# Moving the weight-residue subtractions and one sum of squares from VectorE to GpSimd

## The edit

The subtraction for `w_lo` goes from VectorE's program to GpSimd's, for all 190 granules. Before the three norms of `x`, GpSimd adds seven of the eight squared tiles (m = 0 to 6) into `sumsq`, and TensorE sums `sumsq` and the eighth tile. In the first output projection, the load of its second unit's weights moves behind the wait for that projection's start and behind two adaLN loads. Every other `unit_low` and `take_low` in VectorE's program is removed in the same way as in the lines shown.

```diff
@@ SyncE
-            load_unit(sp, n + 2, w_even_out, 256)
             sp.wait_ge(unit_done, U["out0"])
             for j in range(4):
-                if 0 < j < 3:
-                    load_unit(sp, n + 2 * j + 2, w_even_out, 256 * j + 256)
+                if j:
+                    load_unit(sp, n + 2 * j, w_even_out, 256 * j)
                 load_ada(sp, 4 + 2 * j, 0, 12 + 2 * j)
                 load_ada(sp, 5 + 2 * j, 0, 13 + 2 * j)
@@ TensorE, norm_x
-                column_sums(u, [lambda j, m=m: sq[:, m % 2, j * P:(j + 1) * P] for m in range(KD)], tokens // P,
-                            lambda m: pe.wait_ge(sq_ready, KD * norm + m + 1), sq_used)
+                waits = ((sq_used, 6 * (norm + 1)), (sq_ready, KD * (norm + 1)))
+                column_sums(u, [lambda j: sumsq[:, j * P:(j + 1) * P], lambda j: sq[:, 1, j * P:(j + 1) * P]], tokens // P,
+                            lambda m: pe.wait_ge(*waits[m]), None)
@@ ScalarE, square_x
-                        act.wait_ge(sq_used, (KD - 1) * norm + m - 1)
+                        act.wait_ge(sq_used, 6 * norm + max(1, m - 2))
@@ VectorE
-            def take_low(n, i=0):
-
-                if n < N_GRANULES:
-                    dve.wait_ge(high, n + 1 + 4 * i)
-                    vt(w_lo[:, n % 4], raw[:, n % 2], w_hi[:, n % 4].bitcast(F32), ALU.subtract).then_inc(low, 1)
-
-            def unit_low(n, i=0):
-
-                take_low(n, i)
-                take_low(n + 1, i)
-
...
-            conv_tile(0, {2: 6, 13: 8, 24: 10, 30: 12})
+            conv_tile(0)
+            ada_sums(U["conv"] + 2, 2)
+            conv_tile(1)
+            ada_sums(None, 3, dst=ada_acc_c)
             psum_read(dve, U["conv"] + 3)
             gate_inputs(2)
-            ada_sums(U["conv"] + 2, 2)
-            unit_low(14)
-            conv_tile(1, {11: 16, 23: 18})
-            ada_sums(None, 3, dst=ada_acc_c)
-            unit_low(20)
@@ GpSimd
+            def take_low(n, i=0):
+
+                pool.wait_ge(high, n + 1 + 4 * i)
+                nc.gpsimd.tensor_tensor(w_lo[:, n % 4], raw[:, n % 2], w_hi[:, n % 4].bitcast(F32), ALU.subtract).then_inc(low, 1)
+
+            def take_lows(first, turns):
+
+                with pool.Fori(0, turns) as i:
+                    for j in range(4):
+                        take_low(first + j, i)
+
+            def sum_squares(norm, tokens):
+
+                for m in range(1, KD - 1):
+                    pool.wait_ge(sq_ready, KD * norm + m + 1)
+                    if m > 1:
+                        pool.wait_ge(sq_used, 6 * norm + m - 1)
+                    one = sq[:, 0, 0:tokens] if m == 1 else sumsq[:, 0:tokens]
+                    nc.gpsimd.tensor_tensor(sumsq[:, 0:tokens], one, sq[:, m % 2, 0:tokens], ALU.add).then_inc(sq_used, 1)
...
+            take_low(0)
+            take_low(1)
             pool.wait_ge(h_ready, KD)
             nc.gpsimd.memset(conv_u[:, :, :], 0.0).then_inc(sem("conv_zero"), 1)
+
+            n = G["conv"] + 2
+            take_lows(n, 2)
+            take_low(n + 8)
+            take_low(n + 9)
+            take_lows(n + 10, 4)
...
+            take_lows(G["out0"] + 2, 2)
+            sum_squares(0, T)
+            take_lows(G["up00"] + 2, 17)
+            sum_squares(1, T)
+            take_lows(G["in1"] + 2, 3)
+            take_lows(G["out1"] + 2, 2)
+            sum_squares(2, LAT)
+            take_lows(G["up10"] + 2, 16)
+            take_low(N_GRANULES - 2)
+            take_low(N_GRANULES - 1)
```

More of the change, by code:

```diff
@@ L1327, in give_back, with normed @@
                 nc.vector.tensor_copy(mark[:, u % 2:u % 2 + 1], acc[:, u % 2, 0, 0:1]).then_inc(set_free[u % 2], units)
-            def normed(u, use, stage, tokens, l, comp, units=1, second_low=None):
+            def normed(u, use, stage, tokens, l, comp, units=1):
                 psum_full(dve, u)
@@ L1351, in normed @@
                         low_part(m - 1)
-                    if m == 1 and second_low is not None:
-                        take_low(second_low)
                 low_part(KD - 1)
@@ L1403, in add_squares, with y_units @@
                 ins.then_inc(sem("ysq_used"), 1)
-            def y_units(first, n, norm, tokens, add, adas=None):
-                unit_low(n + 2)
+            def y_units(first, norm, tokens, add, adas=None):
                 if adas:
@@ L1412, in y_units @@
                         y_unit(first + j, slice(2 * j, 2 * j + 2), tokens, add, adas=adas[j] if adas else 0)
-                        if j < 2:
-                            unit_low(n + 2 * j + 4)
                         if adas:
                             ada_sums(first + j + 1, 6 + 2 * j, pairs=2)
-                        if j == 2:
-                            unit_low(n + 8)
                         add_squares(norm, 2 * j, tokens)
@@ L1439, in _ @@
                     to_diagonals(diag0, st[:, 1], NT, diag_ready)
-            take_low(0)
             u = U["ada"]
@@ L1449, in _ @@
             sd.wait()
-            normed(U["n0"], 0, 0, T, 0, 0, units=2, second_low=1)
-            unit_low(2)
+            normed(U["n0"], 0, 0, T, 0, 0, units=2)
             ada_sums(None, 0, pairs=2)
-            unit_low(4)
             taps_len = LAT + HALF + CTX
@@ L1461, in gate_inputs, with conv_tile @@
                 last.then_inc(sem("sig_used"), 1)
-            def conv_tile(t, lows):
+            def conv_tile(t):
                 dve.wait_ge(sem("sig_used"), t // 2 + 1)
@@ L1475, in conv_tile @@
                     sd.done(ins)
-                    if w in lows:
-                        unit_low(lows[w])
                 sd.wait()
@@ L1516, in _ @@
             nc.vector.tensor_scalar(r8[2], r8[2], -1.0, None, ALU.mult).then_inc(sem("rows_ready"), 1)
-            unit_low(22)
-            conv_tile(2, {9: 24, 23: 26})
-            conv_tile(3, {})
+            conv_tile(2)
+            conv_tile(3)
             nc.vector.tensor_copy(mark[:, 2:3], ident[:, 0:1]).then_inc(sem("conv_done"), 1)
@@ L1637, in ffn @@
                         sd.loop(i, 5 if l else 5 + 2 * 14)
-                        u, n = U[f"up{l}{g}"], G[f"up{l}{g}"]
-                        unit_low(n + 2, i)
+                        u = U[f"up{l}{g}"]
                         if not l:
@@ L1660, in ffn @@
                         u += 1
-                        unit_low(n + 4, i)
                         if not l:
@@ L1677, in ffn @@
                     adas += size
-                    first, n = U[f"down{l}{g}"], G[f"down{l}{g}"]
+                    first = U[f"down{l}{g}"]
                     if g == len(FFN_GROUPS) - 1:
-                        y_units(first, n, norm + 1, tokens, True)
+                        y_units(first, norm + 1, tokens, True)
                     else:
@@ L1686, in ffn @@
                             for j in range(2):
-                                unit_low(n + 2 * j + 2, i)
                                 if carry[j]:
@@ L1697, in ffn @@
                 residual(U[f"n{2 + 3 * l}"] + 1, l, 5, tokens)
-            y_units(U["out0"], G["out0"], 0, T, False, adas=(3, 4, 5, 6))
+            y_units(U["out0"], 0, T, False, adas=(3, 4, 5, 6))
             ffn(0, 0, T, 3, 2)
@@ L1705, in _ @@
             normed(U["n3"] + 1, 2, 3, T, 1, 0)
-            n = G["in1"]
-            unit_low(n + 2)
             nc.vector.memset(poolw[:, :, :], 0.0).then_inc(sem("poolw_zero"), 1)
@@ L1713, in _ @@
             sd.done(nc.vector.tensor_copy(pu[:, :, 8:8 + LAT], inb[:, 0:2, :]))
-            unit_low(n + 4)
             sd.wait()
@@ L1752, in rotary @@
                 psum_read(dve, u)
-            unit_low(n + 6)
-            unit_low(n + 8)
-            unit_low(n + 10)
             head_means(U["qst"], slice(0, NL * N_Q))
@@ L1766, in _ @@
             nc.vector.tensor_copy(mark[:, 6:7], ident[:, 0:1]).then_inc(sem("pool_float"), 1)
-            unit_low(n + 12)
             head_means(U["kst"], slice(NL * N_Q, 36))
@@ L1822, in _ @@
             nc.vector.tensor_copy(mark[:, 8:9], ident[:, 0:1]).then_inc(set_free[1], 1)
-            y_units(U["out1"], G["out1"], 2, LAT, False)
+            y_units(U["out1"], 2, LAT, False)
             ffn(1, 2, LAT, 8, 5)
```

## The program it belongs to

```python
for l in range(DEPTH):                                   # DEPTH = 2
    need_ctx = l < DEPTH - 1
    mod = jnp.split((silu_c @ ada_w[l] + ada_b[l])[:, None, :], 6, axis=-1)
    mod_c = jnp.split(silu_cc @ ada_w[l] + ada_b[l], 6, axis=-1)
    h = modulate(rms_norm(x, mix_pre_g[l]), mod[0], mod[1])
    hc = modulate(rms_norm(xc, mix_pre_g[l]), mod_c[0], mod_c[1])
    y, yc = even_mixer(...) if l % 2 == 0 else odd_mixer(...)   # h @ w_in, mix, concat @ w_out
    x = x + mod[2] * rms_norm(y, mix_post_g[l])
    h = modulate(rms_norm(x, ffn_pre_g[l]), mod[3], mod[4])
    x = x + mod[5] * rms_norm(conv_ffn(h, ffn_w_in[l], ffn_conv_w[l], ffn_w_out[l]), ffn_post_g[l])
    if need_ctx:                                         # the same for the context tokens
        xc = xc + mod_c[2] * rms_norm(yc, mix_post_g[l])
        hc = modulate(rms_norm(xc, ffn_pre_g[l]), mod_c[3], mod_c[4])
        xc = xc + mod_c[5] * rms_norm(conv_ffn(hc, ...), ffn_post_g[l])
```

## Baseline

| | before |
|---|---|
| median of 3 runs | 1907.61 us |
| profiled execution, its own time | 1907.61 us |
| its span | 1905.9 us |
| granted TensorE clock, mean | 0.942 |
| TensorE busy | 1771.0 us (93%) |
| VectorE busy | 1149.3 us (60%) |
| ScalarE busy | 558.5 us (29%) |
| GpSimd busy | 32.6 us (2%) |
| chain that ended last | TensorE 79%, VectorE 13%, ScalarE 3%, DMA 2%, issue 2% |

### Its profile

How to read it: one execution, slowest core, us unless ns; L and a number is a source line. 1 busy time by engine, 2 the same in 40 slices (tenths; PEclk the granted TensorE clock), 3 DMA queues, 4 the chain that set the end, 5 groups by cost and what they waited for, 6 DMA issues and landing times.

```text
span 1905.9 us, 25175 instructions
## 1 busy us (share of the span) xinstructions
PE 1771.0 (93%) x9614; PEld 1501.2 (79%) x9614; DVE 1149.3 (60%) x1899; ACT 558.5 (29%) x786; POOL 32.6 (2%) x68
## 2 busy tenths in 40 slices
PE   5899996777998999999999999999899999999997
PEld 3688875556897888888888888887587878888885
DVE  4787986455856776676755764542884555344344
ACT  3323222652123332123212222231232343222232
POOL 0000000220000000000000000000000000000000
PEclk9899996798987999999999999798999899999997
DMA  8232200012411334433332421040002033233321
GB/s 293 67 89 90 66 25 33 17 39 89 139 61 45 99 121 132 133 100 121 124 119 67 132 74 59 1 135 23 0 1 74 16 110 99 85 103 97 93 81 61
DMA packets 156405, 157.80 MB, mean 83 GB/s; under 512 B 9442, under 2 KB 153506, under 8 KB 156330
## 3 DMA queue, kind: packets, MB, share of 16 engines
q1 hardware_dynamic: 155760, 156.55, 25.8%
q10 hardware_dynamic: 570, 0.22, 0.0%
HBM read 154.63 MB, written 2.12 MB: 82 GB/s over the span
## 4 chain that ended last, share of the span: by engine, by line
PE 79%; DVE 13%; ACT 3%; DMA 2%; issue 2%; POOL 0%; ACTq 0%; SPq 0%; DVEq 0%
PE acc L463 60%; PE acc L518 3%; PE acc L498 3%; DVE conv_u L1474 3%; PE acc L829 2%; PE acc L476 2%; PE acc L808 2%; PE acc L672 1%; DVE tbuf L1344 1%; PE acc L489 1%; DVE h_lo L1336 1%; DVE ada_acc L1266 1%; DVE w_lo L1247 1%; PE acc L650 1%; PE acc L510 1%
## 5 line engine op out<-in xcount | busy, mean ns | idle before, releaser
L463 PE MATMUL acc<-h_hi,w_hi 128*128 128x512 f32 x1744 | 520.0, 357 | 18.4 <-DVE h_lo L1336 8.3
L463 PE MATMUL acc<-h_hi,w_lo 128*128 128x512 f32 x1744 | 516.9, 355 | 0.0
L463 PE MATMUL acc<-h_lo,w_hi 128*128 128x512 f32 x1744 | 515.3, 354 | 0.0
L463 PEld LDWEIGHTS acc<-h_hi,w_hi 128*128 128x128 f32 x1744 | 287.9, 191 | 69.4 <-issue 9.0
L463 PEld LDWEIGHTS acc<-h_lo,w_hi 128*128 128x128 f32 x1744 | 286.2, 191 | 47.1
L463 PEld LDWEIGHTS acc<-h_hi,w_lo 128*128 128x128 f32 x1744 | 286.2, 190 | 46.8
L1247 DVE TENSOR_TENSOR w_lo<-raw,w_hi 128x1024 fp32r<-128x1024 f32 x190 | 225.7, 1224 | 90.3 <-ACT w_hi L855 89.8
L855 ACT ACTIVATE w_hi<-raw 128x1024 fp32r<-128x1024 f32 x190 | 193.2, 1053 | 186.8 <-PE acc L463 97.5
L1266 DVE SCALAR_TENSOR_TENSOR ada_acc<-ada_w,cond,ada_acc 128x256 f32<-128x256 f32 x476 | 194.3, 479 | 1.6
L463 PE MATMUL acc<-hid_hi,w_hi 128*128 128x512 f32 (+1 forms) x528 | 160.1, 358 | 0.0
L463 PE MATMUL acc<-hid_lo,w_hi 128*128 128x512 f32 (+1 forms) x528 | 159.5, 356 | 0.0
(11 more groups left out here) (225 smaller groups left out, 1697.9 us busy)
## 6 DMA issues: line engine op xcount, KB each, us to landing
raw<-in_ffn_w_in SPq DMA_DIRECT2D x88, 512.0 KB, 4.7
ada_w<-in_ada_w SPq DMA_DIRECT2D x80, 512.0 KB, 3.6
raw<-in_ffn_w_out SPq DMA_DIRECT2D x40, 512.0 KB, 4.5
raw<-in_even_w_in SPq DMA_DIRECT2D x24, 512.0 KB, 4.3
ada<-in_ada_w SPq DMA_DIRECT2D x8, 1024.0 KB, 12.2
raw<-in_odd_w_in SPq DMA_DIRECT2D x12, 512.0 KB, 3.6
raw<-in_even_w_out SPq DMA_DIRECT2D x8, 512.0 KB, 5.2
raw<-in_odd_w_out SPq DMA_DIRECT2D x8, 512.0 KB, 4.1
```

Source lines behind the costliest of these rows:

```text
L463: last = nc.tensor.matmul(acc[:, s, m, t0:t1], w[:, slot, kk, c], x[:, k, t0:t1], start=(k == 0 and q == 0), stop=(k == ktiles - 1 and q = ...
```

## Measured

Slower: a run takes 0.98% more time than it did.

The changed kernel took 1923.12 us, the median of 6 runs (1916.28 to 1929.25), against 1907.26 us for the kernel before: a ratio of 1.0098, 95% interval 1.0074 to 1.0121. It is slower by 1%, which is clear of the noise but counts as the same at a threshold of 2%; a gain of 55 us was forecast. The profiled execution after has a span of 1922.5 us.

What follows compares the result with a forecast made beforehand. TensorE, busy 93% of the span, was taken to set the time; gains where it waits for VectorE or runs thin work, less 2 to 4 us for the moved load, summed to about 60 us, trimmed to 1853 us, range 1828 to 1885.

Steps and rivals of the forecast that it cites:

- the change can only hide: Long stretches of 768 or 512 tokens: TensorE runs products back to back, so the change gains nothing there.
- The sums of squares: Before the three norms of x: fewer column sums on TensorE remove 12 to 13 us twice and about 6 us, 31 in all.
- mostly under the filler: Before the norms: GpSimd's six adds at 1.85 us, about 11 us, run mostly during TensorE's 70 filler products (17.08 us).
- The convolution: Convolution stretch, 246 to 308 us: some 24 subtractions, 29 us, leave VectorE; TensorE's own work then bounds it; 15 to 18 us gained.
- The first output projection: At its end a subtraction holds VectorE for a weight transfer of 6.79 us; with that projection's subtractions, 12 us gained.
- The entries of the two feed-forwards and of the odd projection: Starts of both feed-forward parts and the odd projection: perhaps 8 us more gained as subtractions leave VectorE.
- a GpSimd subtract hides in units of 11 us: Feed-forward units: two 1024-column subtracts of 2.46 us, 4.9 us together, fit within each unit of 11 us.
- The strongest way to end slower: GpSimd and VectorE slow each other at shared memory; subtracts over 5.5 us pace last feed-forward, convolution taps stretch; about 1935 us; slower 0.08.

## Review

### Why the prediction was wrong

The main cause: while GpSimd subtracts, VectorE's instructions with two inputs from SBUF stand still, a tap of the convolution for 2.0 us and a row of sums for 2.1 us of each subtraction. The subtractions did leave VectorE, 225.7 us of them, but its remaining instructions grew by 262 us (by 240 with the subtractions alone on GpSimd, by 20 with the sums of squares alone). In the layer-0 feed-forward, where VectorE's row sums for the adaLN vectors had ended barely ahead of TensorE's need (0.4 us in one unit), that put ten waits before TensorE, 15.7 us, and stretched 561.1 us to 588.2. With those 68 subtractions alone put back on VectorE, the kernel took 1896.4 us instead of 1923.1, faster than the 1905.9 of the kernel before. That it is GpSimd's reading, and not a late weight or another order, was shown on the kernel before: 56 unused subtractions on GpSimd in that feed-forward, with every real one still on VectorE, made it 1991.7 us, while GpSimd work that only writes, 162 us of it against 198, made it 1918.2. These writes were not free: they stretched the first, one-input step of each row of sums.

The Trainium skill's page "SBUF — State Buffer", section "Who interferes with whom", says that a VectorE instruction with two SBUF inputs contends with a GpSimd instruction that reads SBUF, and not with one that only writes it. The traces agree: weight subtractions of 1.224 us on VectorE became 1.479 in the mean beside reading GpSimd work and stayed at 1.225 beside writes; the residual's multiplication that reads PSUM kept 0.86 us beside GpSimd's adds, its neighbour with two SBUF inputs did not.

Step by step:

- That TensorE bounds the long stretches and "the change can only hide" there: wrong for the layer-0 feed-forward, and this is the step that turned the sign. The sum let 190 subtractions leave VectorE and gave its other instructions their old lengths; they grew by 262 us. TensorE had been busy for all of it, which says nothing on how little time VectorE had left over. VectorE was busy for 367.8 of 561.1 us, yet within each pair of units its taps, products and row sums form a chain from one unit's end to the next one's. There one row of 14 row-sum steps went from 5.75 to 9.9 us, against the 2.36 us of subtractions that went away.
- The sums of squares, 31 us forecast: the right place and sign, the size off. Done alone they gave 11 us. The step that failed is "mostly under the filler" at 1.85 us an add: the adds took 2.15 us and lengthened the residual's pairs of multiply-adds from 1.06 to 2.62 us, so the last add of the first norm ended at 566.4 us, seven after the filler's old end at 559.07, and the column sums took 5.25 us instead of 4.4.
- The convolution, 15 to 18 us forecast from 24 subtractions that leave VectorE: none came. From 103 us to its end 22 subtractions left, 27 us, and with them 20.5 us in which VectorE had waited for their input; yet VectorE was busy for 200.4 of these 205.4 us, 180.1 before. What remained had grown by some 47 us, 33 of them in the 120 taps (124.1 to 157.0 us). The stretch ended at 308.9 us, 308.4 before.
- The first output projection, 12 us forecast since a subtraction held VectorE there for a weight transfer: the residual behind it began 0.5 us earlier. No subtraction holds VectorE there any more, but its row sums and the loads for the adaLN vectors still set the order; how the rest divides between the moved load and the longer row sums wasn't separated.
- The entries of the two feed-forwards and of the odd projection, 8 us: nothing came in sum. From the end of the products that spread the norm over the partitions, it took 29.6 us to the second unit of the layer-0 feed-forward (30.6 before), 16.3 us to the long run of the last feed-forward (15.1) and 69.5 us to the first column sums of layer 1's attention (69.4).
- That a GpSimd subtract hides in units of 11 us: right for the last feed-forward. The mean was 2.735 us, and the long run of products there took 353.6 us, 352.0 before. The same collision more than doubled VectorE's taps in it (746 to 1719 ns in the mean), but no row sums stand there, and TensorE was busy throughout.
- The strongest way to end slower named the collision of the two engines, but at a chance of 0.08, and put its price in the last feed-forward and the convolution's taps. The last feed-forward lost 1.6 us and the convolution 0.5; the loss sat where no term of the sum had looked.

### What to carry to other kernels

Moving an elementwise operation from VectorE to GpSimd frees VectorE only if what runs there meanwhile doesn't collide with it: here instructions that read two tensors from SBUF did, and one with a single input (below). A GpSimd subtract cost a tap of the convolution 2.0 us and saved a subtraction of 1.22 us. Before such a move, ask of each stretch what VectorE runs at that moment and where its operands lie, and how much time it has between its release and the instruction that TensorE waits for; a mean busy share of two thirds hid a chain without slack here. A move that helps in one stretch can be made there alone: the sums of squares alone gave 11 us, and the whole change without the 68 subtractions of the layer-0 feed-forward 9.5 us.

### What was unexpected of the hardware

- Both sides are held. A weight subtraction on GpSimd took at least 2.34 us and at most 7.55; one beside a dense row of VectorE row-sum steps of 0.48 us took 6.90 us, where beside convolution taps of 1.04 us two took 2.78 and 3.13.
- A VectorE instruction with one SBUF input and no PSUM can be hit as well, and by writes: TENSOR_SCALAR on 128x256 went from 348 to 702 ns in the mean beside GpSimd memsets and to 1038 beside subtractions. The Trainium skill's page "SBUF — State Buffer", section "Who interferes with whom", has `tensor_scalar` among the operations that can take the shared ports in a faster mode. The kernel before fits that: another 256 columns cost TENSOR_SCALAR 136 ns (348 to 484 ns at 512 columns) and the two-input form 267 ns (479 to 746).
- Waits of 1.5 and 1.8 us before TensorE were followed, in two of the ten cases, by units with a granted clock of 0.85 and 0.91 in the mean (the two levels are 1.2 and 2.4 GHz, 1.00 is the upper one); behind another of 1.55 us, at 661 us, the window from 642.4 to 680.1 shows 1.00, and so does the unit behind one of 1.82 us, from 924.0 to 942.0.
